# RWKV pass of a hybrid decoder layer: the norm of a superblock's first two x chunks moved into the preceding preparation

### Which function is being tuned?

```python
def rms_norm(x, w, eps=NORM_EPS):
    xf = x.astype(jnp.float32)
    y = xf * lax.rsqrt(jnp.mean(xf * xf, axis=-1, keepdims=True) + eps)
    return (y * w.astype(jnp.float32)).astype(x.dtype)

u = rms_norm(h, norm1_w[layer])
p = u @ w_in[layer]
y_rwkv = rwkv7_mixer(p[..., :RWKV_IN], ...)   # recurrence over tokens, 8 heads of 64
```

### What was edited?

The sums of the first two chunks of the superblock after next are made on ACT in piece 18 of the current preparation, and DVE scales them in piece 19, so that at the beginning of the next preparation `utok` already holds them. PE transposes them and ACT and DVE copy them in piece 0. Chunks 2 and 3, where there are any, are summed in piece 0, scaled in piece 1 and transposed and copied in piece 2. The squares go to a buffer of their own, `xsq`, and the wait for the transposition of the chunk two before moves from ACT's square to DVE's scaling. The first superblock keeps its own order. The scaling remains on DVE, ahead of the rest of its piece.

```diff
+    xsq = sb("xsq", [128, D], BF16)
...
+    def x_part(t, i, at0, here, ahead):
+        def some(s, first):
+            return [(s, c) for c in range(first, min(SBS[s][1], first + 2))]
+        if t == 0 and i in (here, here + 1):
+            got = some(0, 2 * (i - here))
+        else:
+            got = some(t, 2) if t > 0 and i == at0 else []
+        return got + (some(t + 1, 0) if i == ahead and t + 1 < NSB else [])
+
+    def x_sums(t, i):
+        return x_part(t, i, 0, 0, 18)
+
+    def x_scaled(t, i):
+        return x_part(t, i, 1, 0, 19)
+
+    def x_turned(t, i):
+        if t > 0 and i == 0:
+            return [(t, c) for c in range(min(SBS[t][1], 2))]
+        return x_part(t, i, 2, 1, None)
...
# PE
-            if i in (1, 2):
-                for c in range(n):
-                    if c // 2 != i - 1:
-                        continue
+            if x_turned(t, i):
+                for _, c in x_turned(t, i):
                     q.wait_ge(*u_tok[t, c])
...
# ACT
-            if i in (0, 1):
-                for c in range(2 * i, min(n, 2 * i + 2)):
-                    xi = x_index(t, c)
-                    q.wait_ge(*ld_x[xi % NXB][xi])
-                    if xi >= 2:
-                        q.wait_ge(*p_x[X_SEQ[xi - 2]])
-                    x_sq.done(e.activation(out=utok[xi % 2][:, :], in_=xb[xi % NXB][:, :], func=AF.Square, accum_out=st[:, c:c + 1]), (t, c))
...
+            for s, c in x_sums(t, i):
+                xi = x_index(s, c)
+                q.wait_ge(*ld_x[xi % NXB][xi])
+                x_sq.done(e.activation(out=xsq[:, :], in_=xb[xi % NXB][:, :], func=AF.Square, accum_out=st[:, c:c + 1]), (s, c))
...
# DVE
-            if i in (0, 1):
-                for c in range(2 * i, min(n, 2 * i + 2)):
-                    xi = x_index(t, c)
-                    ins = e.tensor_scalar(out=utok[xi % 2][:, :], in0=xb[xi % NXB][:, :], scalar1=st[:, 8 + c:9 + c], scalar2=None, op0=ALU.mult)
-                    u_tok.done(ins._wait_ge(*x_rs[t, c]), (t, c))
+            for s, c in x_scaled(t, i):
+                xi = x_index(s, c)
+                if xi >= 2:
+                    q.wait_ge(*p_x[X_SEQ[xi - 2]])
+                ins = e.tensor_scalar(out=utok[xi % 2][:, :], in0=xb[xi % NXB][:, :], scalar1=st[:, 8 + c:9 + c], scalar2=None, op0=ALU.mult)
+                u_tok.done(ins._wait_ge(*x_rs[s, c]), (s, c))
```

More of the change, by code:

```diff
@@ L713, in prep @@
             full = is_full(t)
-            if i in (1, 2):
+            if x_turned(t, i):
                 if t > 0:
                     q.wait_ge(*p_pj[t - 1, proj_order(t - 1)[-1]])
-                for c in range(n):
-                    if c // 2 == i - 1 and c % 2 == 0:
+                for _, c in x_turned(t, i):
+                    if c % 2 == 0:
                         ins = e.activation(out=uT[:, :, c * 128:(c + 1) * 128], in_=ringT["x", t, c][:, :].rearrange("p (k t) -> p k t", k=8), func=AF.Copy)
                         u_Ta.done(ins._wait_ge(*p_x[t, c]), (t, c))
-            if i in (0, 1):
-                for c in range(2 * i, min(n, 2 * i + 2)):
-                    xi = x_index(t, c)
-                    q.wait_ge(*ld_x[xi % NXB][xi])
-                    if xi >= 2:
-                        q.wait_ge(*p_x[X_SEQ[xi - 2]])
-                    x_sq.done(e.activation(out=utok[xi % 2][:, :], in_=xb[xi % NXB][:, :], func=AF.Square, accum_out=st[:, c:c + 1]), (t, c))
[L728 to L731, removed]
+            for s, c in x_sums(t, i):
+                xi = x_index(s, c)
+                q.wait_ge(*ld_x[xi % NXB][xi])
+                x_sq.done(e.activation(out=xsq[:, :], in_=xb[xi % NXB][:, :], func=AF.Square, accum_out=st[:, c:c + 1]), (s, c))
+                ins = e.activation(out=st[:, 4 + c:5 + c], in_=st[:, c:c + 1], func=AF.Ln, scale=1.0 / D, bias=kc[:, EPS:EPS + 1])
+                x_ln.done(ins._wait_ge(*x_sq[s, c]), (s, c))
+                ins = e.activation(out=st[:, 8 + c:9 + c], in_=st[:, 4 + c:5 + c], func=AF.Exp, scale=-0.5)
+                x_rs.done(ins._wait_ge(*x_ln[s, c]), (s, c))
             if i in (6, 7, 8, 9):
@@ L859, in prep @@
             full = is_full(t)
-            if i in (1, 2):
+            if x_turned(t, i):
                 if t > 0:
                     q.wait_ge(*p_pj[t - 1, proj_order(t - 1)[-1]])
-                for c in range(n):
-                    if c // 2 == i - 1 and c % 2 == 1:
+                for _, c in x_turned(t, i):
+                    if c % 2 == 1:
                         ins = e.tensor_copy(out=uT[:, :, c * 128:(c + 1) * 128], in_=ringT["x", t, c][:, :].rearrange("p (k t) -> p k t", k=8))
                         u_Tv.done(ins._wait_ge(*p_x[t, c]), (t, c))
-            if i in (0, 1):
-                for c in range(2 * i, min(n, 2 * i + 2)):
-                    xi = x_index(t, c)
-                    ins = e.tensor_scalar(out=utok[xi % 2][:, :], in0=xb[xi % NXB][:, :], scalar1=st[:, 8 + c:9 + c], scalar2=None, op0=ALU.mult)
-                    u_tok.done(ins._wait_ge(*x_rs[t, c]), (t, c))
+            for s, c in x_scaled(t, i):
[4 more added lines that the diff above has]
+                u_tok.done(ins._wait_ge(*x_rs[s, c]), (s, c))
             for cc in proj_of(t, i):
```

### Where does the old version spend its time?

The page is one execution under the profiler, slowest core; times in us unless marked ns, Lnnn a source line. Parts: engine busy times, 40 slices in busy tenths (PEclk is TensorE's granted clock), DMA queues, the critical chain, the costliest instruction groups (busy, mean ns, idle before and its releaser), DMA issues.

```text
span 3023.9 us, 85757 instructions; the slowest of 8 cores (2995.9 to 3023.9 us)
## 1 busy us (share of the span) xinstructions
PE 2182.3 (72%) x35553; PEld 1318.0 (44%) x35684; DVE 1703.6 (56%) x2826; ACT 1720.2 (57%) x3460; POOL 728.6 (24%) x1180
## 2 busy tenths in 40 slices
PE   2567776776767777766666676646887477999997
PEld 1355445554545555554444444423333133333343
DVE  2566556654666556565666655633333185757574
ACT  3677767776767667666656655455444252535231
POOL 0322213321222113121221111032443530212121
PEclk9778878788778777877787777768999699878899
DMA  5000001000110110000000001051322880111101
GB/s 147 29 30 3 30 30 31 17 16 30 31 30 3 30 30 10 17 16 16 16 16 16 16 2 36 17 152 33 74 60 44 144 133 28 47 42 43 41 28 42
DMA packets 57018, 119.34 MB, mean 39 GB/s; under 512 B 7008, under 2 KB 30560, under 8 KB 56640
## 3 DMA queue, kind: packets, MB, share of 16 engines
q1 hardware_dynamic: 26112, 93.96, 9.4%
q0 software_dynamic: 30528, 19.90, 5.2%
HBM read 116.42 MB, written 17.30 MB: 44 GB/s over the span
## 4 chain that ended last, share of the span: by engine, by line
PE 40%; DVE 23%; ACT 21%; issue 11%; DMA 2%; POOL 2%; POOLq 1%; SPq 0%; DVEq 0%; ACTq 0%
PE pb L510 11%; PE pcq L543 6%; PE pcq L1636 4%; ACT utok L727 2%; DVE TT L948 2%; PE pcq L1248 2%; PE pcq L1628 2%; DVE NL L937 2%; PE pb L1636 2%; PE pb L1257 2%; PE pb L1208 2%; DVE At L921 2%; DVE t L923 2%; PE pbf L561 1%; ACT NL L800 1%
## 5 line engine op out<-in xcount | busy, mean ns | idle before, releaser
L510 PE MATMUL pb<-uT,w_in_bf 128*128 128x256 bf16 (+2 forms) x1815 | 350.4, 353 | 58.3 <-ACT lwbuf L738 38.1
L747 ACT ACTIVATE tmp<-pb,pc 128x256 f32<-128x256 f32 (+2 forms) x234 | 131.8, 567 | 256.9 <-PE pb L510 256.5
L510 PEld LDWEIGHTS pb<-uT,w_in_bf 128*128 128x128 bf16 x1872 | 189.2, 108 | 203.3 <-issue 107.2
L948 DVE TENSOR_TENSOR TT<-pcq,TT 128x512 bf16<-128x512 f32 x325 | 209.7, 683 | 89.9 <-PE pcq L543 88.9
L543 PE MATMUL pcq<-NL 64*64 64x64 bf16 x9360 | 221.4, 205 | 45.1 <-DVE S L976 22.7
L1628 PE MATMUL pcq<-u2T,wu 128*128 128x512 bf16 x914 | 236.5, 414 | 18.0 <-DVE hal L1731 13.9
L1043 POOL COPY carry<-tmp 128x1 f32<-128x1 f32 x234 | 43.4, 186 | 849.9 <-ACT tmp L747 849.3
L543 PEld LDWEIGHTS pcq<-NL 64*64 64x64 bf16 x9360 | 196.6, 120 | 108.8 <-issue 102.7
L543 PE MATMUL pcq<-TT,NL 64*64 64x64 bf16 x5200 | 150.2, 205 | 82.0 <-ACT NL L800 42.1
L800 ACT ACTIVATE NL<-pcq 128x512 bf16<-128x512 f32 x325 | 190.3, 598 | 8.4 <-PE pcq L543 7.5
L543 PEld LDWEIGHTS pcq<-TT,NL 64*64 64x64 bf16 x5200 | 126.7, 120 | 117.0 <-issue 104.5
(11 more groups left out here) (247 smaller groups left out, 5350.1 us busy)
## 6 DMA issues: line engine op xcount, KB each, us to landing
xb<-xl SPq DMA_DIRECT2D x65, 512.0 KB, 3.8
hb<-hmid SPq DMA_DIRECT2D x33, 512.0 KB, 3.6
wu<-w_up POOLq DMA_DIRECT2D x176, 64.0 KB, 3.2
xbc<-xl SPq DMA_DIRECT2D x18, 512.0 KB, 6.6
hmid<-xrc SPq DMA_DIRECT2D x17, 512.0 KB, 3.2
out<-hb SPq DMA_DIRECT2D x16, 512.0 KB, 2.7
w_dn_bf<-w_down POOLq DMA_DIRECT2D x22, 256.0 KB, 20.7
kbuf<-w_in SPq DMA_DIRECT2D x4, 896.0 KB, 5.8
```

The source lines that it names most:

```text
L510: ins = e.matmul(b[:, 0:W], w_in[:, dk, cc * 128:(cc + 1) * 128], uT[:, dk, 0:W], start=(dk == 0), stop=(dk == 7))
L747: ins = e.activation(out=tmp[z % 2][:, 1:W + 1], in_=ringP["pj", t, cc][:, 0:W], func=AF.Copy, scale=pc[:, MU + cc:MU + cc + 1])
L948: ins = e.tensor_tensor(out=TT[x][n][:, :, :], in0=two(ringC["T", ch, lev]), in1=TT[x][o][:, :, :], op=ALU.add)
```

### What were the times without the change?

| | before |
|---|---|
| median of 3 runs | 3024.14 us (3009.0 to 3054.29) |
| profiled execution, its time | 3025.87 us |
| span of its slowest core | 3023.9 us |
| spans of the 8 cores | 2995.9 to 3023.9 us |
| granted TensorE clock, mean by core | 0.793 to 0.823 |
| busy, share of span | PE 72%, DVE 56%, ACT 57%, POOL 24% |
| chain that ended last | PE 40%, DVE 23%, ACT 21%, issue 11%, DMA 2%, POOL 2% |
| ACT squares and sums into `utok` (L727) | 65 times, 38.5 to 1819.9 us, 2% of the chain |

### Faster or slower?

| | before | after |
|---|---|---|
| median | 3016.76 us (4 runs, 3009.0 to 3054.29) | 2939.81 us (4 runs, 2935.86 to 2943.07) |
| spans of the 8 cores in the profiled execution | 2995.9 to 3023.9 us | 2922.0 to 2933.9 us |
| granted TensorE clock in it, median of each die | 0.803, 0.818 | 0.837, 0.836 |
| busy, share of its slowest core's span | PE 72%, DVE 56%, ACT 57% | PE 73%, DVE 58%, ACT 58% |

A forecast was written before the change was run, and what follows sets the result against it. The prediction took one serial chain through the in-order engines to bound the beginning of a superblock. Terms of 53 and 36 us sum to 89 us, cut to 72 us: likeliest 2952 us, range 2912 to 2998 us.

The forecast's parts named there:

- 4 chunks: 53 us forecast: 4-chunk superblocks: net 4.8 us saved in each, 53 us over 11 superblocks.
- 8.1 us of waiting: Beginning of a 4-chunk superblock: ACT's sums and DVE's scaling hold the chain twice, 8.1 us per superblock.
- 2.5 us for a copy and two scalings: 4-chunk beginning: a copy into uT of some 1 us and two scalings of 0.75 us come back.
- The 0.8 us: 4-chunk end: ACT's sums around the evictions of TA and Ul delay the next transpositions by some 0.8 us.
- 2 chunks: 36 us forecast: 2-chunk superblocks: net 4.5 us saved in each, 36 us over 8 superblocks.
- 4.5 us a superblock: 2-chunk beginning: 6.0 us of norm, transposition and copy on the chain, less about 1.5 us that stays.
- the sums fit into ACT's idle 3.55 us: 2-chunk superblock: the sums made ahead fit into an idle gap of 3.55 us on ACT.
- The discount of a fifth, 89 to 72 us: Whole kernel: about four fifths of the 89 us sum taken, 72 us, because other waits will end last in places.
- The late load of chunks 2 and 3: Reason for the discount: this load starts only after the scaling in piece 19; no separate size given.
- The granted clock: Reason for the discount: PE, with less idle time, may be granted a lower clock; no separate size given.
- The other side: Sums and scaling delay TA, Ul and M, late load stalls ACT: about 3045 us; slower by over 2%, chance 0.05.

### Why was the prediction right, and where a term missed?

The prediction was 2952 us with a range of 2912 to 2998 us; the measured median is 2939.81 us, and the ratio 0.9765 (0.9744 to 0.9786). The gain forecast was 72 us, and some 71 us were measured. The 12 us between the two times are the base: the forecast was counted from 3024.14 us, the median of the three runs there were, and the ratio from some 3010.6 us.

**Main cause.** At the beginning of a superblock DVE stood in front of its scaling of the x chunks until ACT had made their sums, and the first masks of the recurrence stood behind that scaling in the same queue, though PE had made what they mask (3.3 us earlier in the superblock shown). The change takes the sums out from in front of the scaling: DVE's idle time before it fell from 66.4 us (63 times) to 3.7 us (2 times), and the time from A_tok, ACT's first copy in a superblock, to its first copy of a projection fell by 69.4 us over eleven 4-chunk intervals and by 35.8 us over eight 2-chunk ones. Part of it is given back at the ends of the superblocks, 17.0 and 15.8 us, where the sums now stand in front of ACT's evictions. Net 52.3 + 18.9 + 2.4 us (the interval between the two kinds) = 73.6 us in the traces.

**4 chunks: 53 us forecast, 52.3 us in the traces.** The forecast was 5.6 us won at the beginning of a superblock (8.1 us of waiting, less 2.5 us for a copy and two scalings) and 0.8 us lost at its end, where TA and Ul, two results of the recurrence, come behind the sums: 4.8 us. The parts were 6.3 us won and 1.5 us lost, 4.8 us. Each was 0.7 us too small, and that they cancelled is luck. The 0.8 us had no working: 3.2 us of sums less the two gaps of 0.75 and 2.24 us is 0.2 us. By the runs the part is a little smaller: with the new order in the 4-chunk superblocks alone the kernel took 2961.85 us, ratio 0.9839 (0.9819 to 0.9859), a gain of 48 us. That DVE need not wait for the sums of chunks 2 and 3, which are made one piece ahead of their scaling but in the same superblock, was rightly forecast: with these sums put back into the piece of their scaling, the kernel took 2977.36 us, 40 us more.

**2 chunks: 36 us forecast, 18.9 us in the traces. This is the term that was mis-sized.** The beginning was right: 4.5 us a superblock forecast and measured. The step that failed is "the sums fit into ACT's idle 3.55 us". That gap did exist in front of the A_tok copy, but ACT's copy of the gate stands in the same piece behind the sums, and PE waited for it ahead of the very transpositions that end the gap: 3.33 us in one superblock, 23.0 us in 7 waits, none before. The ends grew by 2.0 us each. With the sums moved behind that copy, the ends came back from 443.3 to 429.8 us; 8.1 us of the 13.5 us were kept, and the kernel took 2932.7 us, ratio 0.9748 (0.9733 to 0.9763), 5 us less, which by itself is within the noise. An idle gap is only free for work that stands behind everything its end depends on. That the new order is worth 22 us and not more in the 2-chunk superblocks and the single chunk is shown by the kernel of 2961.85 us, which lacks it there.

**The discount of a fifth, 89 to 72 us.** It came out near the measured 71 us by luck, as neither of the two reasons named for it held. The late load of chunks 2 and 3 cost ACT no wait at all on the slowest core: its one wait for x, 1.6 us, is for the first load of the kernel. The granted clock was not lower but higher: 0.825 to 0.843 on the cores of the runs after, against 0.808 to 0.828 in the runs of before that the experiments are compared with. What made the 89 us too much was the 17 us of the 2-chunk superblocks alone.

**The other side.** The slower outcome, put at about 3045 us without a sum behind it, named what could be lost: sums ahead of TA and Ul, and ACT waiting for the load. The first is real: PE's wait for Ul grew from 6.4 us to 33.8 us, and with the sums made ahead left out it was 4.0 us, the ends were back at 660.3 and 427.0 us, and the kernel took 2917.84 us. But at 17.0 us it was a quarter of what the same superblocks won. The second did not come.

**The buffer.** A buffer of its own for the squares, in the old order, took 3008.77 us against 3009.13 us, ratio 1.0002 (0.9985 to 1.002): by itself it has no part in the gain.

### What carries over to other kernels?

When several engines walk one list of steps in order, look in the chain for pairs "A computes a scale, B applies it" in the same step, with urgent work behind B. Moving A's half one step ahead paid here even though its work was not smaller (37.4 us in the traces for chunks 2 and 3), and cost nothing at the other end; the sums that were moved into the preceding superblock gave back 17.0 us there. Where work is moved into an idle gap, name what the end of the gap waits for, on all engines, and put the moved work behind all of that in its queue: one copy that stood on the wrong side cost 13.5 us at the ends of eight superblocks, of which 8.1 us came back when the sums were put behind it. Check a gain by cutting the period at two or three marks that both kernels have, since shares of the chain (2% for the square, before and after) didn't show it.

### What was not expected of the hardware?

PE was granted more clock, not less. Over the first 1750 us, all of them in the RWKV pass, the mean granted clock was 0.75 to 0.80 on the eight cores before and 0.80 to 0.82 after (1 is full speed), with PE busy for a mean of 1218 us and 1242 us. The Trainium skill, in "TensorE: Matmul & The Clock Gate", Part 1, says that the array's clock is set by how busy PE has lately been. These means agree in direction, but the core with the lowest clock before, core 0 with 0.75, also had the longest busy time, 1244.8 us, and no run here separates cause from effect.

The higher clock is a possible other source of the gain, and the traces bound it. At the same mean of 0.80, core 2 of before took 1778.4 us for the 20 intervals of the table, cores 0 and 1 of the kernel with the buffer alone 1771.5 and 1777.7 us, and core 7 of after 1711.7 us. So 60 to 67 us of the 73.6 us are there at equal clock, and the rest may go with it. The time from first projection to table load, mostly PE's projections, was 146.0 us before and 146.1 us after over the 4-chunk superblocks, so the higher mean made no visible part of the gain there.
